# Half-width level masks, a 64x64 state and two moved evictions in a one-core transformer kernel

**Trace summary.** The page is one execution under the profiler, slowest core; times in us unless marked ns, Lnnn a source line. Parts: engine busy times, 40 slices in busy tenths (PEclk is TensorE's granted clock), DMA queues, the critical chain, the costliest instruction groups (busy, mean ns, idle before and its releaser), DMA issues.

```text
span 2401.6 us, 31246 instructions
## 1 busy us (share of the span) xinstructions
PE 2199.4 (92%) x12918; PEld 1776.4 (74%) x12918; DVE 1054.9 (44%) x1460; ACT 605.6 (25%) x1205; POOL 1189.6 (50%) x660
## 2 busy tenths in 40 slices
PE   6987588689999999998987799999999988999999
PEld 5764487567788888875776578888877767888887
DVE  6775453541363113256799562203244565420220
ACT  2233433321322012121321422102114553210210
POOL 4551000465266666663233156666664334666665
PEclk9997699799999999998898999999999999999999
DMA  5220000232133333321111022333322212333332
GB/s 188 84 88 18 2 4 21 62 96 88 38 95 96 97 97 96 97 88 60 45 53 53 18 67 91 98 97 96 101 91 71 62 53 62 97 96 96 97 96 87
DMA packets 49656, 182.55 MB, mean 76 GB/s; under 512 B 5504, under 2 KB 5632, under 8 KB 49280
## 3 DMA queue, kind: packets, MB, share of 16 engines
q1 hardware_dynamic: 49248, 179.10, 23.9%
q10 hardware_dynamic: 288, 1.77, 0.2%
HBM read 178.75 MB, written 2.10 MB: 75 GB/s over the span
## 4 chain that ended last, share of the span: by engine, by line
PE 80%; DVE 13%; ACT 4%; issue 2%; POOL 1%; DMA 0%; ACTq 0%; DVEq 0%; SPq 0%; POOLq 0%
PE PB L1568 22%; PE PB L1569 21%; PE PB L1571 21%; PE PB L1532 11%; DVE AR L890 5%; ACT AR L418 3%; PE PB L1535 1%; PE PB L1550 1%; PE PB L1625 1%; DVE AR L893 1%; DVE HN L893 1%; DVE AR L897 1%; DVE SM L933 1%; POOL WL L402 1%; DVE SM L1340 1%
## 5 line engine op out<-in xcount | busy, mean ns | idle before, releaser
L1569 PE MATMUL PB<-AR_r,WL 128*128 128x512 f32 (+1 forms) x2496 | 963.8, 388 | 0.0
L400 POOL TENSOR_SCALAR WH<-W 128x1024 fp32r<-128x1024 f32 x328 | 353.5, 1078 | 1174.0 <-PE PB L1571 804.2
L402 POOL TENSOR_TENSOR WL<-W,WH 128x1024 fp32r<-128x1024 f32 x328 | 836.3, 2550 | 27.4
L1571 PE MATMUL PB<-AR_r,WH 128*128 128x512 f32 (+1 forms) x2496 | 606.2, 385 | 0.0
L1569 PEld LDWEIGHTS PB<-AR_r,WL 128*128 128x128 f32 x2496 | 475.2, 190 | 97.6 <-issue 4.8
L1571 PEld LDWEIGHTS PB<-AR_r,WH 128*128 128x128 f32 x2496 | 463.5, 189 | 93.0
L1568 PE MATMUL PB<-HN_r,WH 128*128 128x512 f32 x1256 | 506.9, 404 | 0.6 <-POOL WL L402 0.6
L1568 PE MATMUL PB<-AR_r,WH 128*128 128x512 f32 (+1 forms) x1240 | 471.2, 383 | 12.5 <-ACT AR L418 8.1
L418 ACT ACTIVATE AR<-AR 128x512 f32<-128x512 f32 (+4 forms) x278 | 160.6, 616 | 780.9 <-DVE AR L893 680.3
L1532 PE MATMUL PB<-AR 64*64 64x64 f32 (+4 forms) x4496 | 296.8, 261 | 58.9 <-ACT AR L418 38.0
L1532 PEld LDWEIGHTS PB<-AR 64*64 64x64 f32 (+3 forms) x4496 | 237.6, 160 | 98.5 <-issue 43.4
(11 more groups left out here) (101 smaller groups left out, 1070.2 us busy)
## 6 DMA issues: line engine op xcount, KB each, us to landing
W<-weights_in SPq DMA_DIRECT2D x328, 512.0 KB, 3.6
C<-constants_in SPq DMA_DIRECT2D x1, 2784.0 KB, 16.6
H<-x_in SPq DMA_DIRECT2D x4, 512.0 KB, 6.9
h_out<-H SPq DMA_DIRECT2D x8, 256.0 KB, 4.7
AR<-mem_in ACTq DMA_DIRECT2D x1, 1024.0 KB, 5.1
V<-vectors_in ACTq DMA_DIRECT2D x1, 703.0 KB, 4.4
C<-constants_in SPq DMA_DIRECT2D x1, 68.0 KB, 3.4
```

Source lines behind the costliest of these rows:

```text
L400: pool.tensor_scalar(WH[:, u % 2, :], w, 1.0, 1.0, ALU.mult, ALU.mult).then_inc(sems["w_round"], 1)
L402: pool.tensor_tensor(WL[:, u % 2, :], w, WH[:, u % 2, :].bitcast(F32), ALU.subtract)\
L1569: pe.matmul(out, ll, rh, start=False, stop=False)
L1571: ins = pe.matmul(out, lhs(k)[0], rhs(k)[0], start=False, stop=stop and k == KT - 1)
```

**Old kernel.**

- Time, 3 runs: 2406.07 us median (2404.06 to 2406.44)
- The profiled execution: 2403.41 us, its span 2401.6 us
- PE busy: 2199.4 us, 92%
- DVE busy: 1054.9 us, 44%
- ACT busy: 605.6 us, 25%
- POOL busy: 1189.6 us, 50%
- Mean granted PE clock: 0.961 of full speed

**Task.**

```
# RWKV-7, per head (64 wide), 8 heads
S_t = S_{t-1} (diag(w_t) - kk_t^T (a_t * kk_t)) + v_t^T k_t ;  y_t = S_t r_t
# gated linear attention, per head (key 64, value 128), 4 heads, b the running sum of the gates
att[t,s] = sum_d q[t,d] k[s,d] exp(b[t,d] - b[s,d])      for s <= t
o = att @ v + (q * exp(b)) @ state
state = exp(b_last) * state + (k * exp(b_last - b))^T @ v
```

**Change tried.**

1. Level masks (l from 1): `copy_predicated` now goes over the second halves of the columns only, and the products `GQE`, `GKE` for levels 2 to 7 over the halves that the masks use (queries the second, keys the first). PE still multiplies everything. The 16 matmuls of a level now alternate between the two row halves of the array, and their banks are evicted in the order 4, 6, 5, 7.
2. State: `GS` and `TG` hold the two 64x64 blocks of a pair compactly (128 rows by 64). Each 128-wide matmul of the state becomes two 64x64 ones, one for each head. `state_read` writes heads q=0 and q=1 into banks 3 and 7, and `innovation` is two instructions; `next_state` is one addition instead of two.
3. `y_state` goes ahead of `y_chunk`: behind `corner(t, 2)` instead of behind `corner(t, 3)`, and at the end ahead of the last `state_read`.
4. On ACT the copies to `GKT` go ahead of the Silu of unit 26. On DVE `evict(26)` goes into the loop, ahead of the last three top-k rounds and their end.

```diff
-        GS = [pk(a, 1, 128) for a in (15, 16, 17)]
+        GS = [AR[:, a, 0:256].rearrange("p (a n) -> p a n", n=64) for a in (15, 16, 17)]
+        LEVEL_ORDER = (0, 2, 1, 3)
...
+                if i == 26:
+                    for n in range(2):
+                        act.wait_ge(sems["ke_tr"], n + 1)
+                        f(GKT[:, 2 * n:2 * n + 2, :], PB[4 + n][:, :].rearrange(...), ACT.Copy)...
                 if i >= 26:
                     act.wait_ge(sems["ev_dve"], EVD[i])
...
-                tt(SA[r], W1[r], four(3)[r], ALU.subtract).then_inc(*D.inc("sa_ev"))
+                for q in range(2):
+                    tt(SA[r, :, 64 * q:64 * q + 64], W1[r, :, 64 * q:64 * q + 64],
+                       PB[(3, 7)[q]][r, 0:256].rearrange("p (a n) -> p a n", n=64), ALU.subtract).then_inc(*D.inc("sa_ev"))
...
-                tt(g1[0:64, :, 0:64], TG[0:64, :, 0:64], four(4)[0:64, :, 0:64], ALU.add).then_inc(*D.inc())
-                tt(g1[64:128, :, 64:128], TG[64:128, :, 64:128], four(4)[64:128, :, 64:128], ALU.add)\
-                    .then_inc(*D.inc("g_ev"))
+                tt(GS[(c + 1) % 3], TG, PB[4][:, 0:256].rearrange("p (a n) -> p a n", n=64), ALU.add).then_inc(*D.inc("g_ev"))
...
-                if i in QK_AT:
+                if i in QK_AT or i == 26:
                     evict(i)
...
+                            size = LEVELS[l]
+                            dst, src = (v.rearrange("p (a g h n) -> p a g h n", a=4, h=2, n=size)[:, :, :, 1, :]
+                                        for v in (ATT[:, n, :], PB[4 + n][:, :]))
+                            some = mask.bitcast(mybir.dt.uint32).rearrange("p (g h n) -> p g h n", h=2, n=size)[:, :, 1, :]
+                            dve.copy_predicated(dst, some.unsqueeze(1).to_broadcast([P, 4, 64 // size, size]), src)\
...
-                        tt(GQE, GQ, GE[(l + 1) % 2], ALU.mult).then_inc(*D.inc("lv_in"))
-                        tt(GKE, GK, GE[(l + 1) % 2], ALU.mult).then_inc(*D.inc("lv_in"))
+                        for dst, src, half in ((GQE, GQ, 1), (GKE, GK, 0)):
+                            size = LEVELS[l + 1]
+                            d_, s_, e_ = (v if l == 0 else v.rearrange("p a (g h n) -> p (a g) h n", h=2, n=size)[:, :, half, :]
+                                          for v in (dst, src, GE[(l + 1) % 2]))
+                            tt(d_, s_, e_, ALU.mult).then_inc(*D.inc("lv_in"))
...
-            evict(26)
             evict(27)
...
+                take(7)
                 for p in range(4):
-                    last = mm(PB[3][r, tile(p)], TA[:, 4 * (c % 2) + p, :], GS[c % 3][:, p, :])
+                    for q in range(2):
+                        v = slice(64 * q, 64 * q + 64)
+                        last = mm(PB[(3, 7)[q]][r, 64 * p:64 * p + 64], TA[v, 4 * (c % 2) + p, :], GS[c % 3][v, p, :])
...
-                        mm(PB[4][:, tile(p)], TOKK[t % 2][r, p, :], TOKV[t % 2][r, p, :], start=p == 0, ...)
+                        for q in range(2):
+                            v = slice(64 * q, 64 * q + 64)
+                            mm(PB[4][v, 64 * p:64 * p + 64], TOKK[t % 2][r, p, v], TOKV[t % 2][r, p, v], start=p == 0, ...)
...
+            def y_state(t):
+
+                pe.wait_ge(sems["g_ev"], 2 * t + 1)
                 take(5)
                 take(6)
+                for p in range(4):
+                    for c in range(2):
+                        for q in range(2):
+                            v = slice(64 * q, 64 * q + 64)
+                            last = mm(PB[5 + c][v, 64 * p:64 * p + 64], GS[(2 * t + c) % 3][v, p, :], px(R0 + p, t, 64 * c, 64)[v], ...)
+                last.then_inc(*T.inc("ys_mm"))
...
-                    for n in range(4):
-                        q, th = n // 2, n % 2
+                    for th in range(2):
+                        take(4 + th)
+                        take(6 + th)
                         for e in range(4):
                             t, p = 2 * th + e // 2, e % 2
+                            for q in range(2):
+                                r = slice(64 * q, 64 * q + 64)
+                                last = mm(PB[4 + 2 * q + th][:, tile(e)], k_[r, p, tile(t)], q_[r, p, tile(t)])
```

More of the change, by code:

```diff
@@ L754, in _ @@
                     f(GED, GED, ACT.Exp, scale=1.0 / 16).then_inc(*A.inc("g_ede"))
[L755 to L759, removed]
                 if i == 28:
@@ L1847, in state_read, with y_chunk @@
                     for p in range(4):
[L1848 removed]
+                        for q in range(2):
+                            v = slice(64 * q, 64 * q + 64)
+                            mm(PB[4][v, 64 * p:64 * p + 64], TOKK[t % 2][r, p, v], TOKV[t % 2][r, p, v], start=p == 0, stop=False,
+                               skip_group_check=True)
             def state_add(c):
                 t, r = c // 2, slice(64 * (c % 2), 64 * (c % 2) + 64)
[L1853 removed]
+                pe.wait_ge(sems["sa_ev"], 2 * c + 2)
                 for p in range(4):
[L1855 removed]
+                    for q in range(2):
+                        v = slice(64 * q, 64 * q + 64)
+                        last = mm(PB[4][v, 64 * p:64 * p + 64], TOKB[t % 2][r, p, v], SA[r, p, v], start=False, stop=True,
+                                  skip_group_check=True)
                 last.then_inc(*T.inc("gu_mm"))
                 free[4] = ("g_ev", c + 1)
[L1859 to L1861 removed]
+            def y_state(t):
+                pe.wait_ge(sems["g_ev"], 2 * t + 1)
                 take(5)
                 take(6)
+                for p in range(4):
+                    for c in range(2):
+                        for q in range(2):
+                            v = slice(64 * q, 64 * q + 64)
+                            last = mm(PB[5 + c][v, 64 * p:64 * p + 64], GS[(2 * t + c) % 3][v, p, :], px(R0 + p, t, 64 * c, 64)[v],
+                                      start=p == 0, stop=False, skip_group_check=True)
+                last.then_inc(*T.inc("ys_mm"))
+            def y_chunk(t):
+                pe.wait_ge(sems["sa_ev"], 4 * t + 4)
+                pe.wait_ge(sems["ys_mm"], t + 1)
                 for e in range(4):
[L1865 removed]
+                    for x, plane in ((SA, AQ_[t % 2]), (TOKV[t % 2], BQ_[t % 2])):
                         for c in range(2):
@@ L1868, in y_chunk @@
                                 r, v = slice(64 * c, 64 * c + 64), slice(64 * q, 64 * q + 64)
[L1869 to L1876, removed]
+                                last = mm(PB[5 + c][v, 64 * e:64 * e + 64], x[r, e, v], sub(plane + q, c, 4 + e),
+                                          start=False, stop=True, skip_group_check=True)
                 last.then_inc(*T.inc("y_mm"))
@@ L1897, in _ @@
                 corner(t, 2)
+                if t:
+                    y_state(t - 1)
                 if t < 3:
@@ L1923, in _ @@
             state_add(6)
+            y_state(3)
             state_read(7)
             y_chunk(3)
-            y_state(3)
             pe.wait_ge(sems["y_ev"], 8)
@@ L2097, in _ @@
                         pe.wait_ge(sems["ev_dve"], EVD[9])
-                    for n in range(4):
-                        q, th = n // 2, n % 2
-                        r = slice(64 * q, 64 * q + 64)
-                        take(4 + n)
+                    k_, q_ = (GK, GQ) if l == 0 else (GKE, GQE)
+                    for th in range(2):
+                        take(4 + th)
+                        take(6 + th)
                         for e in range(4):
                             t, p = 2 * th + e // 2, e % 2
[L2104 to L2108, removed]
+                            for q in range(2):
+                                r = slice(64 * q, 64 * q + 64)
+                                last = mm(PB[4 + 2 * q + th][:, tile(e)], k_[r, p, tile(t)], q_[r, p, tile(t)])
+                                if e == 3:
+                                    last.then_inc(*T.inc("lvl_mm"))
+                        free[4 + th], free[6 + th] = ("lvl_ev", 4 * l + 2 * th + 1), ("lvl_ev", 4 * l + 2 * th + 2)
                 if i - 2 in QK_AT:
```

21 lines of the change are left out of this document (9 added, 12 removed).

**Outcome.** Change in run time: -1.5%.

| | before | after |
|---|---|---|
| Time, median | 2406.26 us (2404.06 to 2408.58, 4 runs) | 2372.01 us (2371.01 to 2372.35, 4 runs) |
| Ratio | | 0.985 (95% interval 0.9832 to 0.9868) |
| Profiled execution's span | 2401.6 us | 2370.1 us |

The changed kernel is faster by 34 us (32 to 40 by the interval); 42 were forecast. Timed again beside other runs of the kernel before, it came to 0.9838 (0.9825 to 0.9851): 36 to 42. Outside the two stages the traces take 1027 to 1035 us, whatever the kernel, so the table of lengths behind the experiments is sharper than the times: by the trace, the stage of the levels and all behind it became 26.7 us shorter (28 forecast), the recurrence 5.1 (14 forecast).

The account below looks back on a forecast made before the run. PE was taken to set the pace in the recurrence and early levels, DVE from 1197 to 1323 us. Savings of 14 us (recurrence) and 28 us (levels and tail) gave 2406 - 42 = 2364 us, range 2355 to 2372, chance 0.63.

Parts of the forecast that it names:

- part 1: RWKV recurrence: 64x64 state matmuls, moved `y_state` and fewer additions save 14.5 us in sum, taken as 14.
- The prices in part 1: Recurrence: at 31 ns a record, `state_read`, product and `state_add` take 0.5 us each, `y_state` 1.0.
- the wait of 0.8 us: Recurrence, ahead of a tile's last-but-one `widen`: a new PE wait, named as a sign that the forecast holds.
- the one at the inverse: Recurrence, tiles 1 and 2: the first `state_add` gains nothing; PE only waits longer for DVE's inverse and correction.
- The rival without overlap: Recurrence: 64x64 pairs don't overlap (53 ns a record), so it gains 5 us instead of 14: 2373 us; chance 0.09.
- The clock rival: Recurrence: more idle PE lowers its clock; below 0.67 all 42 us are lost, at 0.6 2422 us; chance 0.05.
- the forecast's own list: Signs of being wrong: copies still at 0.6 us, clock below 0.9 from 303 us, PE waiting over 3 us for DVE's scan.
- Waits for DVE: Recurrence: PE waits longer at the inverse, 0.8 us at `y_state`'s new place, 0.76 newly visible, 0.9 for `innovation` uncovered.
- Part 2: GLA levels and tail: 5 us at levels 0 to 2, 10.5 to level 7, 2 of DVE's idle, 10.4 after: -28.
- The strides: Levels: strided DVE work costs what halving saves, 2376 us, or 2367 if only one- and two-element runs suffer; chance 0.13.
- the forecast's sign of being wrong: Levels: DVE's halved copies would still take 0.6 us, where 0.35 us was forecast.
- The PSUM rule: Recurrence: different row tiles can't use one bank at once; `y_state` would take 1.7 us, but the forecast took 1.0.

Follow-up runs that it names:

- run 11: The changed kernel with the levels' copies and products back at full width on DVE, all else as changed: 0.9893 (0.9877 to 0.9910) of the kernel before.

**Why the prediction was right or wrong.**

- **Faster, 42 us:** right in sign, and too large by 8 against the 34 first measured (by 3 against the 39 of the second timing, whose interval just reaches 42). By the traces what is missing lies in part 1, the recurrence.
- **The prices in part 1:** right. Twice the records at `corner`'s 31 ns; the wait of 0.8 us came (0.87), and the one at the inverse grew to 2.00 as the step said. The rival without overlap falls: PE did lose 13.8 us of work.
- **The step that failed:** the forecast counted PE's pieces and DVE's waits, and took the stops for "issue" as they were. The pieces it shortened were the long ones, in which instructions had time to arrive (4.3 us for 126 records in the long stretch of before without a stop); their doubled records at 31 ns are as fast as instructions come (126 in 3.3 to 4.3 us). The stops rose from 6.2 and 6.6 us to 9.5 to 12.3, by 4.2 on average: half of the 8 us that are missing. They stand in the profile of before as waits that nothing explains, and their spacing was there to be counted. Of the rest most is PE's own work: by the forecast's pieces 17 us of it go (4.6 for each of three tiles, 3.4 at the end), and 14.5 went on average. The clock is a part of that, 1.5 us in the first trace; how the remainder divides stays open.
- **The clock rival** came true in part: behind tile 0 the clock was at 0.5 for a short time in five of the six traces, and in neither of the two of the old code; it cost 1.5 us in the first trace. By the forecast's own list (below 0.9 from 303 us on) that was a sign of being wrong; on average over the recurrence it stayed far above 0.67, at 0.94. The recurrence in sum: 121.3 us over six traces of the same code, 127.4 over two of the old one: -6 where -14 stood.
- **Waits for DVE:** about 3 us more were in the sum, 3.8 came on average; new ones stand in tile 3 and at the end (0.76, 0.32 and others). Not tested by itself.
- **Part 2** (-26.7 from level 0 to the end, -28 forecast) is right in sum. Its stretches: to level 2 -6.1 (forecast -5; 3.2 of it is the clock at level 0, which the forecast did not have, and the order itself gave 1.44 at each of levels 0 and 1, with 2.06 us a level instead of 1.7); level 2 to 7 -12.1 (-12.5); level 7 to unit 29 -9.5 (-10.4); 1 us is given back behind it, which no run explains. So the first of these sums came out by luck.
- **The strides:** at levels 1 and 2, with runs of one and two elements, the copies paid nearly the full price (788 ns; the full width's median before was 738), from runs of four on the half (437). Four copies of level 1 take 2.52 us in the change and 2.66 at full width in run 11:

```profile
1168.65 2.52 DVE L1383 COPY_PREDICATED AR<-C,PB 128x256 f32<-128x256 uint32 x4 [0.81 <-PE PB L1535]
...
1171.07 2.66 DVE L1380 COPY_PREDICATED AR<-C,PB 128x512 f32<-128x512 uint32 x4 [0.81 <-PE PB L1529]
```

  So the forecast's sign of being wrong, copies that still take 0.6 us, came at two levels of seven. PE sets the pace up to level 2, so it cost little. The Trainium skill's lines of 16 bytes (SBUF — State Buffer, Door 1: The DMA port swizzle) fit this split, four values of 4 bytes; whether they are its cause no run shows, since the copies also read PSUM. The prediction gave them 3 us.
- **The PSUM rule** of the Trainium skill (TensorEngine Tiling (Array Packing), Restrictions and Gotchas): `y_state` sends both row halves into one bank and took 1.07 us, not the 1.7 that the prediction worked out from the rule.

**What to carry to other kernels.**

Where a trace shows idle time without a cause, count the instructions between the stops: if the count is the same each time, or a multiple of it, PE is short of instructions, and there shorter ones don't help. Splitting a long matmul into two short ones pays up to the point where instructions arrive no faster; merging two with the same weights seems to give some of it back (one trace). Time that PE gains in a chain of hand-overs can come with a lower clock, as in five of six traces here, so ask of every saved microsecond what PE does meanwhile.

**What the runs showed of the hardware.**

- A record of 8 columns takes as long as one of 64: 31 ns, two row halves alternating.
- PE's instructions: 16 KB a load, 125 to 127 matmul records each, and 3.3 to 4.3 us from one resumption to the next where PE stops twice in a row in the kernels with the compact state.
- With the two row halves of PE in turn the clock came back sooner than with one after the other: level 0's 32 records in 2.65 to 3.21 us against 6.51, in ten kernels against three.
- `copy_predicated` in strides, from PSUM: 788 ns in runs of 4 and 8 bytes, 437 ns from 16 bytes on, for the same 256 elements.
